# Gate and up units of a SwiGLU in pairs by Strassen's scheme: seven block products in place of eight

### What is the reference?

```python
def swiglu(h, w_in, w_out):
    g, u = jnp.split(h @ w_in, 2, axis=-1)
    return (jax.nn.silu(g) * u) @ w_out
...
        xp = xp + swiglu(rms_norm(xp, norm_ffn[l]), w_ffn_in[l], w_ffn_out[l])
        xs = xs + swiglu(rms_norm(xs, norm_ffn[l]), w_ffn_in[l], w_ffn_out[l])
```

### What was edited?

Two gate units (or two up units) of one step are taken together as a 2 x 2 block matrix: unit by half of the contraction. The activations are a 2 x 2 block matrix too: half of the contraction by half of the tokens (516). Seven products of sums of blocks (the Winograd form of Strassen's scheme) replace the eight block products.

- Activations: seven combinations of `x * gain * rs_ca` for each of four pairs of chunks, each split in high and low part, are made once for each layer by VectorE and ScalarE, woven into `caout` and following it. `rs_ca` is the norm factor of the cross attention, kept from before it; `rs` is corrected for it later.
- Weights: GpSimd makes four sums of 128 x 512 for each pair and splits seven blocks of 128 x 512 (before: four).
- TensorE: a product is 2 tiles of 258 tokens x 4 chunks x 3 passes. Four of the products accumulate in PSUM on top of what an earlier product left there, once VectorE has read that. Six further banks take part.
- VectorE reads the partial sums of all 14 tiles of a pair, and combines them into four quarters of `gate`.
- The down units are unchanged, but the first waits for all quarters of `hid_lo`. Up pairs are ahead of gate pairs in a step.

The diff, cut to its core (`low` and `high` on GpSimd are the two instructions that split 512 columns of a weight unit; `value` and `join` are single VectorE instructions over 516 tokens, and `low` of VectorE too):

```diff
+PRODUCTS = ("B11", "T2", "B21", "T3", "T1", "T4", "B22")
+PAIR_BANKS = [(7, 0), (3, 4), (7, 0), (3, 4), (5, 6), (3, 4), (5, 6)]
+OPENING = (0, 1, 4)
...
+    pair = [(b, "dve") for banks in PAIR_BANKS for b in banks]
     if name.startswith("ffnpre"):
-        return three("dve")
+        return pair
     if name.startswith("ffnend"):
-        return three("dve") * 11
+        return pair + three("dve") * 8
     if name.startswith("ffn"):
-        return three("dve") * 12
+        return pair * 2 + three("dve") * 8
...
-            with pool.Fori(0, N_UNITS // 2) as i:
...
+            def pair(l, ph, i, m):
+                a11, a12, a21, a22 = (w_raw[:, s, 512 * k:512 * k + 512] for s in range(2) for k in range(2))
+                first, second = w_sum[:, 0, :], w_sum[:, 1, :]
+                slot = lambda w, b: w[:, b % 4 // 2, 512 * (b % 2):512 * (b % 2) + 512]
+                def started(n):
+                    pool.wait_ge(sem["product_started"], at("product_started", ph, i, 7 * m + n))
+                def summed(n):
+                    pool.wait_ge(sem["w_summed"], at("w_summed", ph, i, 4 * m + n))
+                def split_low(b, src):
+                    pool.wait_ge(sem["hi_split"], at("hi_split", ph, i, 7 * m + b + 1))
+                    low(slot(w_lo, b), src, slot(w_hi, b), "block_split")
+                pool.wait_ge(landed[0], 16 * pairs_ahead(ph, i) + (16 * m + 16))
+                if m == 0:
+                    pool.wait_ge(sem["unit_started"], at("unit_started", ph, i))
+                if not ph.startswith("ffnpre"):
+                    started(-1)
+                pool.sem_inc(gate_sem["pool"], 1)
+                high(slot(w_hi, 0), a11)
+                pool.wait_ge(landed[1], 16 * pairs_ahead(ph, i) + (16 * m + 16))
+                if ph.startswith("ffnpre"):
+                    pool.wait_ge(stored["k"], stored_before(l, 1, CA_HEADS))
+                pool.sem_inc(gate_sem["pool"], 1)
+                pool.tensor_tensor(first, a21, a22, ALU.add).then_inc(sem["w_summed"], 1)
+                split_low(0, a11)
+                summed(1)
+                pool.sem_inc(gate_sem["pool"], 1)
+                pool.tensor_tensor(second, first, a11, ALU.subtract).then_inc(sem["w_summed"], 1)
+                pool.tensor_tensor(a21, a11, a21, ALU.subtract).then_inc(sem["w_summed"], 1)
+                started(0)
+                summed(2)
+                pool.sem_inc(gate_sem["pool"], 1)
+                high(slot(w_hi, 1), second)
+                split_low(1, second)
+                started(1)
+                pool.sem_inc(gate_sem["pool"], 1)
+                high(slot(w_hi, 2), a12)
+                pool.tensor_tensor(second, a12, second, ALU.subtract).then_inc(sem["w_summed"], 1)
+                split_low(2, a12)
+                pool.wait_ge(sem["block_split"], at("block_split", ph, i, 7 * m + 3))
+                summed(4)
+                pool.sem_inc(sem["unit_split"], 1)
+                high(slot(w_hi, 3), a21)
+                split_low(3, a21)
+                started(2)
+                pool.sem_inc(gate_sem["pool"], 1)
+                high(slot(w_hi, 4), first)
+                split_low(4, first)
+                started(3)
+                pool.sem_inc(gate_sem["pool"], 1)
+                high(slot(w_hi, 5), a22)
+                split_low(5, a22)
+                pool.wait_ge(sem["block_split"], at("block_split", ph, i, 7 * m + 6))
+                pool.sem_inc(sem["unit_split"], 1)
+                started(4)
+                pool.sem_inc(gate_sem["pool"], 1)
+                high(slot(w_hi, 6), second)
+                split_low(6, second)
...
+                def pair(ph, i, m, p, ready=None, after=None):
+                    for b, name in enumerate(PRODUCTS):
+                        pe.wait_ge(sem["block_split"], at("block_split", ph, i, 7 * m + b + 1))
+                        for t in range(2):
+                            bank = PAIR_BANKS[b][t]
+                            if b in OPENING and m == 0:
+                                pe.wait_ge(sem["freed_dve"], at("freed_dve", ph, i, {7: -9, 0: -2, 3: -3, 4: -2, 5: -1, 6: 0}[bank]))
+                            else:
+                                pe.wait_ge(sem["freed_dve"], bank_wait(ph, i, p)[1])
+                            for kp in range(CH // 2):
+                                if ready and t == 0:
+                                    ready(b, kp)
+                                tokens = slice(PART * t, PART * t + PART)
+                                hi, lo = combination("hi", kp, name)[:, tokens], combination("lo", kp, name)[:, tokens]
+                                c = slice(512 * (b % 2) + P * kp, 512 * (b % 2) + P * kp + P)
+                                for j, (w, a) in enumerate(((w_hi, hi), (w_hi, lo), (w_lo, hi))):
+                                    mm = pe.matmul(lin[bank][:, 0:PART], w[:, b % 4 // 2, c], a,
+                                                   start=(b in OPENING and kp == 0 and j == 0),
+                                                   stop=(kp == CH // 2 - 1 and j == 2), skip_group_check=True)
+                                    if t == 0 and kp == 0 and j == 0:
+                                        mm.then_inc(sem["product_started"], 1)
+                            mm.then_inc(sem["tile_done"], 1)
+                            p += 1
+                        if after:
+                            after(b)
+                    return p
...
                     pe.wait_ge(sem["half_split"], at("half_split", ph, i, u + 1))
+                    pe.wait_ge(sem["hid_lo"], at("hid_lo", ph, i, 4))
...
+                pair(f"ffnpre{l}", 0, 0, 0, ready=combined, after=square_sums)
                 with pe.Fori(0, FFN_STEPS - 1) as i:
                     p = 0
-                    for u in range(4):
-                        p = project(f"ffn{l}", i, u, p)
-                    for u in (4, 5):
-                        p = down(f"ffn{l}", i, u, p)
-                p = 0
-                for u in range(3):
-                    p = project(f"ffnend{l}", 0, u, p)
-                for u in (3, 4):
-                    p = down(f"ffnend{l}", 0, u, p, last=(u == 4))
+                    for m in range(2):
+                        p = pair(f"ffn{l}", i, m, p)
+                    for u in range(2):
+                        p = down(f"ffn{l}", i, u, p, 2)
+                p = pair(f"ffnend{l}", 0, 0, 0)
...
+                dve.wait_ge(sem["tile_done"], at("tile_done", source, 3, 6))
+                dve.wait_ge(sem["freed_dve"], at("freed_dve", source, 3, 3))
+                value(2, "B11", "B11")
+                value(3, "B11", "B11")
+                add(3, 5)
+                value(3, "T1", "B12")
+                dve.wait_ge(sem["freed_dve"], at("freed_dve", source, 3, 6))
+                value(3, "T3", "B22")
+                low(2, "B11")
+                low(3, "B11")
+                square(3, 5)
+                value(3, "T2", "B11")
+                joins(3)
+                value(2, "B21", "B21")
+                value(3, "B21", "B21")
+                made(34)
+                join(3, "T4", "B21", ALU.subtract, "T2")
+                low(3, "T2")
+                low(2, "B21")
+                low(3, "B21")
+                low(3, "T3")
+                gate_read(f"ffnpre{l}", 0, 0, 0)
+                for t, (a, b) in enumerate(TILES):
+                    dve.wait_ge(sem["rooted"], at("rooted", ph, 0, t + 1))
+                    dve.tensor_tensor(rs[:, a:b], rs[:, a:b], rs_ca[:, a:b], ALU.mult).then_inc(sem["root_scaled"], 1)
+                    dve.wait_ge(sem["root_scaled"], at("root_scaled", ph, 0, t + 1))
+                    dve.reciprocal(rs[:, a:b], rs[:, a:b]).then_inc(sem["rsqrted"], 1)
+                value(2, "B22", "B22")
+                value(3, "B22", "B22")
+                low(3, "T1")
+                low(3, "T4")
+                low(2, "B22")
+                low(3, "B22")
+                assert count[0] == MADE and lows[0] == len(LO_ORDER)
+                dve.wait_ge(sem["rsqrted"], at("rsqrted", ph, 0, 3))
...
+            FIRST, SECOND = slice(0, HALF), slice(HALF, TOK)
+            QUARTERS = [(0, FIRST), (1, SECOND), (1, FIRST), (0, SECOND)]
+            def read(ph, i, p, b, saved, out, factor, op):
+                for t in range(2):
+                    tokens = slice(PART * t, PART * t + PART)
+                    q = p + 2 * b + t
+                    if saved is not None:
+                        dve.wait_ge(sem["freed_dve"], at("freed_dve", ph, i, p + 2 * saved + t + 1))
+                    dve.wait_ge(sem["tile_done"], at("tile_done", ph, i, q + 1))
+                    bank = lin[PAIR_BANKS[b][t]][:, 0:PART]
+                    if factor is None:
+                        op_ = dve.tensor_copy(out[:, tokens], bank)
+                    else:
```

(132 more changed lines are left out.)

242 lines of the change are left out of this document (181 added, 61 removed).

### What does the profiler show before the change?

How to read it: one execution, slowest core, us unless ns; L and a number is a source line. 1 busy time by engine, 2 the same in 40 slices (tenths; PEclk the granted TensorE clock), 3 DMA queues, 4 the chain that set the end, 5 groups by cost and what they waited for, 6 DMA issues and landing times.

```text
span 3117.1 us, 54641 instructions
## 1 busy us (share of the span) xinstructions
PE 2976.5 (95%) x20131; PEld 2825.7 (91%) x20131; DVE 1350.5 (43%) x2846; ACT 649.4 (21%) x1612; POOL 963.0 (31%) x989
## 2 busy tenths in 40 slices
PE   7999999999999999999789999999999999999996
PEld 6888988889999999999777778988899999999996
DVE  5555642254343443434733336522344343434436
ACT  3333321142000000000313334222221000000002
POOL 2222333423333333333221102433333333333331
PEclk9999999999999999999999999999999999999998
DMA  3101133311111111111122211232311111111111
GB/s 125 34 27 45 50 109 141 124 64 41 47 47 47 47 47 47 42 46 48 42 78 76 75 69 62 91 139 101 108 47 48 46 42 47 47 47 47 47 47 62
DMA packets 52497, 198.33 MB, mean 64 GB/s; under 512 B 6960, under 2 KB 14000, under 8 KB 49080
## 3 DMA queue, kind: packets, MB, share of 16 engines
q1 hardware_dynamic: 36912, 130.51, 13.8%
q10 hardware_dynamic: 15504, 66.71, 5.9%
HBM read 184.34 MB, written 13.10 MB: 63 GB/s over the span
## 4 chain that ended last, share of the span: by engine, by line
PE 89%; DVE 4%; issue 3%; ACT 2%; POOL 1%; DMA 0%; ACTq 0%; DVEq 0%; POOLq 0%; SPq 0%
PE linear L552 77%; PE ps_mixed L692 2%; PE ps_turned L903 1%; PE linear L620 1%; PE ps_mixed L933 1%; PE ps_turned L656 1%; PE ps_scores L879 1%; PE ps_scores L620 1%; PE ps_mixed L688 1%; PE ps_mixed L700 1%; DVE h_lo L1475 1%; DVE g_lo L1475 1%; DVE rs L1445 1%; POOL w_lo L513 1%; PE ps_scores L617 0%
## 5 line engine op out<-in xcount | busy, mean ns | idle before, releaser
L552 PE MATMUL linear<-h_hi,w_hi 128*128 128x344 f32 x3312 | 1076.6, 325 | 38.2 <-POOL w_lo L513 13.2
L552 PE MATMUL linear<-h_lo,w_hi 128*128 128x344 f32 x3312 | 1061.4, 320 | 0.0
L552 PE MATMUL linear<-h_hi,w_lo 128*128 128x344 f32 x3312 | 1061.2, 320 | 0.0
L508 POOL TENSOR_SCALAR w_hi<-w_raw 128x512 fp32r<-128x512 f32 x492 | 317.8, 664 | 2106.3 <-PE linear L552 2093.2
L552 PEld LDWEIGHTS linear<-h_hi,w_hi 128*128 128x128 f32 x3312 | 625.5, 189 | 58.8 <-issue 45.4
L513 POOL TENSOR_TENSOR w_lo<-w_raw,w_hi 128x512 fp32r<-128x512 f32 x492 | 653.4, 1349 | 0.0
L552 PEld LDWEIGHTS linear<-h_lo,w_hi 128*128 128x128 f32 x3312 | 625.7, 189 | 1.1 <-issue 0.2
L552 PEld LDWEIGHTS linear<-h_hi,w_lo 128*128 128x128 f32 x3312 | 625.6, 189 | 0.0
L1649 DVE TENSOR_TENSOR x<-linear,x 128x344 f32<-128x344 f32 x528 | 272.3, 516 | 210.4 <-PE linear L552 210.2
L552 PE MATMUL linear<-hid_hi,w_hi 128*128 128x344 f32 x1056 | 339.0, 321 | 5.0 <-DVE x L1649 5.0
L552 PE MATMUL linear<-hid_hi,w_lo 128*128 128x344 f32 x1056 | 339.3, 321 | 0.0
(11 more groups left out here) (245 smaller groups left out, 3091.4 us busy)
## 6 DMA issues: line engine op xcount, KB each, us to landing
w_raw<-in_w SPq DMA_DIRECT2D x246, 512.0 KB, 3.6
kv_slotc<-in_mem_cache_k ACTq DMA_DIRECT2D x8, 2048.0 KB, 8.9
kv_slotc<-in_mem_cache_v ACTq DMA_DIRECT2D x8, 2048.0 KB, 9.5
kv_slot<-in_dil_k ACTq DMA_DIRECT2D x4, 1536.0 KB, 6.2
kv_slot<-in_dil_v ACTq DMA_DIRECT2D x4, 1536.0 KB, 6.3
out_y<-answer ACTq DMA_DIRECT2D x6, 688.0 KB, 3.4
x<-in_x ACTq DMA_DIRECT2D x2, 1376.0 KB, 9.7
out_dil_v_out<-v ACTq DMA_DIRECT2D x4, 516.0 KB, 3.0
```

What stands on the lines that cost most here:

```text
L508: pool.tensor_scalar(w_hi[:, s, c], w_raw[:, s, c], 1.0, 0.0, ALU.mult, ALU.add).then_inc(pool_hi, 1)
L552: mm = pe.matmul(out, w[:, slot, cols], a, start=(k == 0 and j == 0), stop=(k == n - 1 and j == 2))
```

### What were the times without the change?

| | before |
|---|---|
| time, median of 3 | 3119.56 us |
| time of the profiled execution | 3118.94 us |
| span of the profile | 3117.1 us |
| TensorE matmul busy | 2976.5 us (95%), 20131 instructions |
| VectorE busy | 1350.5 us (43%) |
| ScalarE busy | 649.4 us (21%) |
| GpSimd busy | 963.0 us (31%) |
| share of the chain that ended last: matmuls into `linear` at L552 | 77% |
| granted TensorE clock, mean | 0.99 |

### What was expected?

The prediction took TensorE's matmuls to bound the SwiGLU. From 3119.6 us it took 104 us for fewer products, added 20 us for late down units and blocks and 22 us for layer starts: 3058 us, range 3030 to 3092 us.

### Did it help?

Change in run time: +1.8%.

The kernel became slower: 3175.82 us (3174.89 to 3179.93 us, 4 runs) against 3120.51 us for the kernel before beside it, a ratio of 1.0182 with a 95% interval of 1.0164 to 1.0199. That is clear of the noise, but less than the 2% from which a difference counts as slower and not as the same. Forecast were 3058 us, with 3030 to 3092 us as the range. The profiled execution has a span of 3173.1 us, with a mean granted TensorE clock of 0.973 (before: 0.990).

A forecast was written before the change was run, and what follows sets the result against it.

The forecast's parts named there:

- The pace of TensorE: SwiGLU products: 258-column matmuls at 0.121 us, a pair 20.3 us instead of 22.7 us, minus 104 us over 44 pairs.
- 0.5 us for late blocks: Loop steps: TensorE waits 0.5 us for GpSimd's late weight blocks in each of 20 steps, part of the plus 20 us.
- The stretch: GpSimd's subtractions or sums for a pair: VectorE's work lengthens them from 1.27 to 1.41 us, up to 20 us a pair.
- the strongest way to the other side: SwiGLU pairs: GpSimd and VectorE stretch each other, a pair costs GpSimd 23 us, time 3135 us; slower was given 0.06.
- The late down units: Loop steps: the first down unit comes late since its split awaits the seventh product, 0.5 us in each of 20 steps.
- The start of a layer: Each SwiGLU's start: last tile's combinations and three reciprocals leave TensorE idle 8 to 14 us a layer, plus 22 us.

### Why was the prediction wrong?

The main cause: in each of the twenty turns of the loop over hidden channels GpSimd delivers the second weight block of the second pair 2.0 us late, because VectorE's multiplications and subtractions with two operands in SBUF run just then and stretch GpSimd's instructions from 1.27 to 1.75 us. TensorE's clock then falls to half for 3.4 us, in 17 of the turns. With those VectorE instructions cut to 8 columns the kernel took 3103.0 us instead of 3175.8 us, a step 64.35 us instead of 68.2 us (before the change: 68.09 us). That is 73 us of the 118 us between forecast and result. Most of the rest is the start of each layer.

- **The pace of TensorE was right.** Seven products in place of eight were to save TensorE's time. From matmuls of 256 columns at 0.120 us the forecast was 0.121 us for 258 columns, 20.3 us for a pair and 104 us saved. The matmuls of the products follow each other at 0.119 to 0.120 us. Without VectorE's wide instructions a step took 64.35 us; the forecast with its waits (2 x 20.3 + 22.7 + 1.0 us) gives 64.3 us.
- **The step that failed first: "0.5 us for late blocks".** The forecast compared GpSimd's work for a whole pair, 18.2 to 20 us, with TensorE's 20.3 us and took it as nearly hidden. What matters is a part of it: from the moment the buffer for the pair's first block is free until its second block is ready. This chain of seven instructions had 8.2 us. It takes 7.6 us undisturbed and 10.2 us in the changed kernel. GpSimd had been idle for 2.7 us right before it, unable to start. A sum over a pair can't show this: GpSimd is busy for 18.2 us with the first pair of a step, as counted, and for 21.2 us with the second.
- **The stretch was undersized.** The forecast took it as 0.14 us for each instruction (1.27 to 1.41 us), from one pair of subtractions in the trace before, where VectorE's instructions have 344 columns. In the chain it is up to 0.48 us for each, 2.6 us in all, beside six instructions of VectorE that are longer now (516 columns) and stand close together. The Trainium skill, SBUF — State Buffer, section "SBUF: two separate sides", states that a VectorE instruction with two SBUF inputs and a GpSimd instruction that reads SBUF exclude each other for the whole instruction. The trace agrees on which instructions meet: a subtraction of VectorE took 1.80 us beside GpSimd and 0.69 us without, and its instructions that read one operand from PSUM stayed at 0.43 us. It does not bear out the whole instruction: the chain undisturbed and six VectorE instructions of 0.6 to 0.7 us would be over 11 us one after another, and they took 10.2 us. The forecast named this stretch as the strongest way to the other side, with 3135 us, but gave it too little weight, and priced it as 23 us of GpSimd for a pair, which did not happen.
- **The clock was left out.** The fall to half behind each 2.0 us of idle time is in no term. It costs less than it seems: with the idle time filled by matmuls the clock stayed up, and a step took 67.4 instead of 68.2 us, for the kernel 3159.7 us. At the start of the layers the clock is at half for another 20.5 and 23.9 us, and no run separates what that costs.
- **The late down units were undersized a little**: 0.5 us for each turn in the sum, about 0.9 us of idle time measured (0.60 and 0.29 us), 8 us more in 20 turns.
- **The start of a layer was undersized**: 8 to 14 us of idle time were forecast for each layer, and 24.5 us were measured, some 3 us of them waits that every turn has. From the end of the cross attention's output to the first down unit 93.0 and 95.1 us were measured, where three pairs need 60.9 us, and the output itself grew by 4.6 and 3.1 us. The forecast counted the dependences behind the last tile and the reciprocals. It left out that VectorE comes to that tile 7.4 us late, with a backlog from the combinations woven into the output (4.5 us of it, by the trace, because sums and subtractions of 516 columns ran beside GpSimd's sums of weights; not tested), and that the fourth product accumulates on the second and so waits for reads that stand behind the three reciprocals. Without the low parts of the combinations the kernel took 3158.4 us, with narrow reciprocals 3166.7 us, each alone. With the reads moved ahead of the reciprocals it took 3174.9 us, as before: 7.9 us of idle time turned up two products later, and the stretch itself fell only to 90.6 and 90.0 us. So the start is bound by the amount of VectorE's work, as long as it takes beside GpSimd, and not by its order alone.
- **A term that nobody counted**: in the last turn of a layer the up pair is followed at once by its down units, and TensorE waits 3.7 us in each layer for the last quarters. This was read from the trace and not tested.

With VectorE's instructions of the turns, the low parts and the reciprocals all made narrow the kernel took 3070.1 us, so they carry 106 of the 118 us. Such a kernel leaves out work that the forecast had to pay for, so 106 us is what the instructions cost and not what a better order would give back. What remains is mainly 12.4 us of TensorE's idle time at the start of each layer (5.0 us ahead of the combinations of the last tile and 4.5 us ahead of the fourth product are the largest), and the last turn.

### What carries over to other kernels?

A scheme that trades multiplications for sums moves work from the engine that has too much to those that had time to spare, and the saving of one eighth of the products here was 5 us of a step of 68 us. Compare the helper's time with the bottleneck's in the shortest window between "may start" and "must be there", not over the period, and price its instructions as they run beside the other engine's new work. Where sums must be made ahead of a stage, count what the engine that makes them still has to do when the last input arrives.

### What did the runs show of the hardware?

Six VectorE instructions of 516 columns with both operands in SBUF lengthened a chain of seven GpSimd instructions from 7.6 to 10.2 us, and were lengthened themselves from 0.7 us to between 1.0 and 1.8 us. Nothing of this was seen beside VectorE instructions that read one operand from PSUM: those took 0.41 to 0.43 us for 258 columns throughout, and GpSimd's subtractions beside them 1.27 to 1.30 us. An idle time of 2.0 us halved TensorE's clock for 3.4 us in 17 of 20 turns of the profiled execution, and in 16 and in 20 of 20 in the executions without low parts and with narrow reciprocals. Idle times of 9 us halved it for 10.2 to 13.7 us at a time. Filling the 2.0 us with matmuls that nobody reads kept the clock up in all 20 turns and made the kernel 16 us faster than the changed one.
